# Layer 0 of a streaming encoder: attention steps placed between weight quarters of the second q, k, v round

## The diff under test

Attention is written as a sequence of steps on TensorE, VectorE and ScalarE. Its steps are taken one slot after each weight quarter of the second q, k, v round (12 slots): heads 0 to 5, and the scores of heads 6 and 7. What is left (the last pair's softmax and outputs, and the layer normalisation) is run before the first quarter of the output projection, of which quarters 2 and 3 wait for the layer normalisation's two halves. v is computed with tokens on the partitions (activations as the stationary operand), so that its transposes fall away and ScalarE alone evicts it. The convolution's taps and additions are spread anew over the quarters; at the end of a q or k group VectorE now does them behind the first two sums of the accumulators, and ScalarE behind all its copies; the layer normalisation's sums run by halves of the tokens, its last steps by halves of the channels; GpSimd masks both diagonal blocks of a head in one operation. Some buffers change their place.

```diff
                 if not (is_first(G) and m < 2):
                     act.wait_ge(acc_free, 4 * G + m - 1)
                 nc.scalar.activation(tmp[:, m % 2], acc[:, m, T:2 * T], ACT.Copy).then_inc(tmp_ready, 1)
+
+            def values(here, m):
+
+                if m % 2:
+                    t = m // 2
+                    act.wait_ge(acc_ready, 4 * here.G + 2 * t + 2)
+                    act.wait_ge(rstd_ready, 2)
...
@@ -618,11 +640,10 @@
 
             def visit(here, before, kc):
                 s, i, b, g, G = here.s, here.i, here.b, here.g, here.G
-                if s.name == "out0" and here.starts:
-                    post(before)
-                    before = None
-                    ln_act_steps(act)
-                    fox_act(act)
+                if s.name == "qkv" and i == 1 and b == 0:
+                    steps[0] = fox_act(act)
+                if s.name == "out0b" and here.starts:
...
@@ -658,15 +679,18 @@
                     if here.starts and c == 1 and g.norm is not None and g.kind != "resid" and s.name in NORMED:
                         norm_act(act, g.norm)
                     narrow_act(act, here, c)
-                    if s.name == "qkv":
-                        n = 12 * i + 4 * b + c
-                        if n >= 1:
-                            conv_taps_act(act, ADDS(n - 1), ADDS(n))
+                    if WOVEN(s, i, c):
+                        tick(steps)
+                    if s.name == "qkv" and c < NCH - 1:
+                        conv_taps_act(act, *ADDS(12 * i + 4 * b + c))
                     if c < NCH - 1:
-                        tick(steps, 4 if s.deltanet else 0)
+                        tick(steps, 4 if s.deltanet else WOVEN(s, i, c, 1))
                     else:
-                        in_turn(steps, s.deltanet, lambda m: sums(G, m), split)
-                if s.deltanet and b == len(s.groups) - 1:
+                        in_turn(steps, s.deltanet, lambda m: values(here, m) if g.kind == "fox2" else sums(G, m), split)
+                        if s.name == "qkv":
+                            conv_taps_act(act, *ADDS(12 * i + 4 * b + c))
+                            tick(steps, WOVEN(s, i, c))
+                if (s.deltanet and b == len(s.groups) - 1) or (s.name == "out0b" and here.starts):
                     for _ in steps[0]:
...
+            clock = [0]
+
+            def exps(n):
                 for p in range(2):
-                    act.wait_ge(fx_dve[p], FOX_MAX(n))
+                    act.wait_ge(fx_max, 2 * n + p + 1)
                     for t in range(TT):
                         w = sc[:, p, t, 0:P * (t + 1)]
-                        nc.scalar.activation(w, w, ACT.Exp, bias=mx[:, p, t:t + 1], accum_out=rsum[:, p, t:t + 1])\
-                            .then_inc(fx_act[p], 1)
+                        last = nc.scalar.activation(w, w, ACT.Exp, bias=mx[:, p, t:t + 1], accum_out=rsum[:, p, t:t + 1])
+                    last.then_inc(fx_exp, 1)
+
+            def turned(n):
                 for p in range(2):
-                    act.wait_ge(fx_pe[p], FOX_TR(n))
-                    nc.scalar.activation(pT[:, p], aux[2 * p + 1][:, 0:384], ACT.Copy).then_inc(fx_act[p], 1)
+                    act.wait_ge(fx_turned, 2 * n + p + 1)
+                    nc.scalar.activation(pT[:, p], aux[2 * p + 1][:, 0:384], ACT.Copy).then_inc(fx_copied, 1)
+
+            def high(n):
                 for p in range(2):
...
+            def ln_high(half):
+                cs = slice(4 * half, 4 * half + 4)
+                for c in range(4 * half, 4 * half + 4):
+                    last = nc.scalar.activation(u_sq[:, c], conv[:, c], ACT.Silu, scale=vec[:, LG + c:LG + c + 1],
+                                                bias=vec[:, LB + c:LB + c + 1])
+                last.then_inc(ln_act, 1)
+                act.wait_ge(ln_act, 3 + half)
+                nc.scalar.activation(hs[0][:, 8 + 4 * half:12 + 4 * half, 0, :], u_sq[:, cs], ACT.Copy).then_inc(ln_hi, 1)
+
+            yield from upto(clock, EARLY(2))
+            exps(0)
+            yield from upto(clock, EARLY(4))
+            turned(0)
+            yield from upto(clock, EARLY(5))
+            exps(1)
+            high(0)
+            yield from upto(clock, EARLY(7))
+            turned(1)
+            yield from upto(clock, EARLY(8))
+            high(1)
+            yield from upto(clock, EARLY(10))
+            exps(2)
+            yield from upto(clock, EARLY(12))
+            turned(2)
+            yield from upto(clock, EARLY(13))
+            high(2)
+            exps(3)
+            yield from upto(clock, LATE(13))
+            act.wait_ge(ln_dve, 1)
+            nc.scalar.activation(u_sq[:], conv[:], ACT.Square).then_inc(ln_act, 1)
+            yield from upto(clock, EARLY(14))
+            turned(3)
+            yield from upto(clock, EARLY(15))
+            act.wait_ge(ln_pe, 2)
+            for t in range(TT):
+                last = nc.scalar.activation(rms[:, t * P:(t + 1) * P], aux[2 * t + 1][:, 384:512], ACT.Sqrt,
+                                            bias=eps[:, 0:1], scale=1.0 / 1024)
+            last.then_inc(ln_act, 1)
+            high(3)
+            yield from upto(clock, EARLY(16))
+            act.wait_ge(ln_dve, 3)
+            ln_high(0)
+            yield from upto(clock, LATE(16))
+            ln_high(1)
 
         def gates_act1(act):
             act.wait_ge(gg_dve, 1)
...
@@ -1048,17 +1119,11 @@
                     if here.starts and c == 1 and s.name in NORMED:
                         norm_dve(dve, g.norm)
                     narrow_dve(dve, here, c)
-                    if s.name == "glu" and i == 1 and 4 * b + c >= 2:
-                        conv_taps_dve(dve, 5 * (4 * b + c - 2), 5)
-                    if s.name == "qkv":
-                        n = 12 * i + 4 * b + c
...
                                 conv_step_of(before, q)
                     else:
-                        room(here, before)
-                        dst = place(here)
-                        in_turn(steps, on, lambda m: sums(here, m, dst[:, m]), split)
-                if s.deltanet and b == len(s.groups) - 1:
+                        if g.kind == "fox2":
+                            long_conv(s, i, b, c)
+                        elif s.name in ("glu", "qkv"):
+                            room(here, before)
+                            dst = place(here)
+                            for m in range(GM):
+                                sums(here, m, dst[:, m])
+                                if m == 1:
+                                    long_conv(s, i, b, c)
+                        else:
+                            room(here, before)
+                            dst = place(here)
+                            in_turn(steps, on, lambda m: sums(here, m, dst[:, m]), split)
+                        if s.name == "qkv":
+                            conv_adds_dve(dve, *ADDS(12 * i + 4 * b + c))
+                            tick(steps, WOVEN(s, i, c))
+                if (s.deltanet and b == len(s.groups) - 1) or (s.name == "out0b" and here.starts):
                     for _ in steps[0]:
                         pass
...
+        def fox_dve(dve):
+            clock = [0]
+
+            def biased(n):
+                for p in range(2):
+                    h = 2 * n + p
+                    dve.wait_ge(fx_scores, h + 1)
+                    dve.wait_ge(fox_cp, 2)
...
+                    dve.wait_ge(fx_masked, 2 * n + p + 1)
+                    for t in range(TT):
+                        last = nc.vector.tensor_reduce(mx[:, p, t:t + 1], sc[:, p, t, 0:P * (t + 1)], AX.X, ALU.max,
+                                                       negate=True)
+                    last.then_inc(fx_max, 1)
+
+            def normed(n):
+                for p in range(2):
+                    dve.wait_ge(fx_exp, 2 * n + p + 1)
+                    nc.vector.reciprocal(rinv[:, p], rsum[:, p]).then_inc(fx_recip, 1)
+                for p in range(2):
+                    dve.wait_ge(fx_recip, 2 * n + p + 1)
+                    for t in range(TT):
+                        w = sc[:, p, t, 0:P * (t + 1)]
+                        last = nc.vector.tensor_scalar(w, w, rinv[:, p, t:t + 1], None, ALU.mult)
+                    last.then_inc(fx_normed, 1)
+
+            def low(n):
+                for p in range(2):
+                    h = 2 * n + p
+                    dve.wait_ge(fx_hi, h + 1)
+                    nc.vector.tensor_tensor(hs[0][:, h, 1, :], aux[2 * p + 1][:, 0:T], hs[0][:, h, 0, :].bitcast(F32),
+                                            ALU.subtract).then_inc(fx_lo, 1)
+
+            def ln_low(half):
+                cs, hc = slice(4 * half, 4 * half + 4), slice(8 + 4 * half, 12 + 4 * half)
+                dve.wait_ge(ln_hi, half + 1)
+                nc.vector.tensor_tensor(hs[0][:, hc, 1, :], u_sq[:, cs], hs[0][:, hc, 0, :].bitcast(F32),
```

(236 more changed lines are left out.)

188 lines of the change are left out of this document (69 added, 119 removed).

## The computation

```python
def fox_conformer_mixer(h, w_in, f_bias, conv_w, conv_b, ln_g, ln_b, w_out):
    proj = h @ w_in
    q, k, v, f_logit, glu_val, glu_gate = jnp.split(proj, splits, axis=-1)
    log_f = jax.nn.log_sigmoid(f_logit.astype(jnp.float32) + f_bias.astype(jnp.float32))
    a_out = forgetting_attention(q.reshape(hs), k.reshape(hs), v.reshape(hs), log_f)   # 8 heads of 128
    a_out = a_out.reshape(bsz, seq, FOX_WIDTH)
    u = glu_val * jax.nn.sigmoid(glu_gate)
    u = causal_depthwise_conv(u, conv_w) + conv_b.astype(u.dtype)                      # 31 taps, 1024 channels
    u = jax.nn.silu(layer_norm(u, ln_g, ln_b))
    return jnp.concatenate([a_out, u], axis=-1) @ w_out
```

## Baseline

| | |
|---|---|
| time, median of 3 | 3003.56 us (3003.24 to 3007.61) |
| profiled execution | 3004.09 us, span 3002.6 us |
| PE busy | 2809.5 us (94% of the span) |
| DVE busy | 1901.6 us (63%) |
| ACT busy | 1406.3 us (47%) |
| POOL busy | 540.5 us (18%) |
| mean granted TensorE clock | 0.963 of full speed |
| HBM | 491.64 MB read, 167 GB/s over the span |

### Its profile

One profiled execution on the slowest core, in us unless ns is written; L12 is line 12 of the kernel. 1 busy time (PEld: TensorE's weight loads), 2 busy tenths in 40 slices (PEclk: granted clock), 3 DMA queues, 4 the chain that ended last, 5 costly groups with the idle time before them and its releaser, 6 DMA issues. The chain is left out here.

```text
span 3002.6 us, 43811 instructions
## 1 busy us (share of the span) xinstructions
PE 2809.5 (94%) x15973; PEld 2453.7 (82%) x15973; DVE 1901.6 (63%) x2484; ACT 1406.3 (47%) x2146; POOL 540.5 (18%) x517
## 2 busy tenths in 40 slices
PE   6987789999999999999989988989899999999997
PEld 5876578888888888887878877878788888888886
DVE  4688547556555555777868668675575655555655
ACT  3465435444444444456365463563444444444443
POOL 4000024111110112411011020011150110210214
PEclk8998779999999999999999999999999999999998
DMA  5444125565555555554445354454456555556553
GB/s 173 156 153 128 55 93 187 182 196 184 188 189 193 185 196 166 192 189 145 148 169 172 113 185 142 147 191 143 154 182 196 182 187 191 188 190 191 187 171 110
DMA packets 246088, 502.26 MB, mean 167 GB/s; under 512 B 10919, under 2 KB 11528, under 8 KB 244392
## 3 DMA queue, kind: packets, MB, share of 16 engines
q1 hardware_dynamic: 237232, 473.99, 48.2%
q0 software_dynamic: 5888, 25.79, 2.6%
q10 hardware_dynamic: 2808, 0.38, 0.1%
HBM read 491.64 MB, written 8.49 MB: 167 GB/s over the span
## 5 line engine op out<-in xcount | busy, mean ns | idle before, releaser
L900 DVE TENSOR_TENSOR w_lo<-raw,w_hi 128x1024 fp32r<-128x1024 f32 (+1 forms) x912 | 1150.7, 1296 | 768.5 <-ACT w_hi L551 767.3
L1677 PE MATMUL acc<-xs,w_hi 128*128 128x512 f32 x5248 | 1333.9, 401 | 60.5 <-ACT w_hi L551 21.3
L551 ACT ACTIVATE w_hi<-raw 128x1024 fp32r<-128x1024 f32 (+1 forms) x912 | 905.8, 1036 | 960.3 <-PE acc L1670 952.9
L1677 PEld LDWEIGHTS acc<-xs,w_hi 128*128 128x128 f32 x5248 | 971.6, 192 | 250.6 <-issue 50.3
L1670 PEld LDWEIGHTS acc<-xs,w_lo 128*128 128x128 f32 x5248 | 685.9, 192 | 44.9 <-DVE w_lo L900 12.8
L1670 PE MATMUL acc<-xs,w_lo 128*128 128x256 f32 x5248 | 706.9, 285 | 9.8 <-DVE w_lo L900 9.8
L1677 PE MATMUL acc<-hs,w_hi 128*128 128x512 f32 x1920 | 469.1, 393 | 13.6 <-issue 10.2
L1677 PEld LDWEIGHTS acc<-hs,w_hi 128*128 128x128 f32 x1920 | 352.5, 190 | 81.5 <-issue 11.8
L558 ACT ACTIVATE tmp<-acc 128x256 f32<-128x256 f32 x456 | 172.3, 383 | 298.0 <-PE acc L1670 258.3
L1670 PEld LDWEIGHTS acc<-hs,w_lo 128*128 128x128 f32 x1920 | 251.4, 191 | 12.6
L1670 PE MATMUL acc<-hs,w_lo 128*128 128x256 f32 x1920 | 255.2, 283 | 0.0
(11 more groups left out here) (288 smaller groups left out, 1609.7 us busy)
## 6 DMA issues: line engine op xcount, KB each, us to landing
raw<-in_w_in SPq DMA_DIRECT2D x136, 1024.0 KB, 5.2
raw<-in_w_gate SPq DMA_DIRECT2D x88, 1024.0 KB, 5.2
raw<-in_w_up SPq DMA_DIRECT2D x88, 1024.0 KB, 5.2
raw<-in_w_down SPq DMA_DIRECT2D x64, 1024.0 KB, 5.1
raw<-in_w_out SPq DMA_DIRECT2D x48, 1024.0 KB, 5.1
raw<-in_w_down SPq DMA_DIRECT2D x32, 768.0 KB, 4.5
L<-g_rows POOLq DMA_DIRECT2D x4, 1536.0 KB, 7.5
I<-g_rows POOLq DMA_DIRECT2D x4, 1536.0 KB, 12.0
```

What stands on the lines that cost most here:

```text
L551: nc.scalar.activation(w_hi[:, c % 2, k], raw[:, c, k], ACT.Copy).then_inc(hi_ready, 1)
L900: nc.vector.tensor_tensor(w_lo[:, c % 2, k], raw[:, c, k], w_hi[:, c % 2, k].bitcast(F32), ALU.subtract).then_inc(lo_ready, 1)
L1677: mm(acc[:, m, :], w_hi[:, c % 2, k, cols], r[:, kk], start=kk == 0, stop=end, skip_group_check=True)
```

## Timing with the edit

New time over old: 0.9737, so faster.

The changed kernel takes 2926.92 us (median of 4, 2913.61 to 2930.53) against 3003.4 us before on the same chip: ratio 0.9737, 95% interval 0.9703 to 0.9772. The profiled execution took 2924.83 us with a span of 2923.3 us and a mean granted clock of 0.974. That is 79.3 us less span than before.

What follows compares the result with a forecast made beforehand. The prediction took a serial stretch of 88.6 us without projection matmuls as the bound. Gap -50, second round +19, first round -8 summed to -39 us, from 3003.6 to 2964.6 us; range 2944 to 2986 us in 8 of 10 cases.

Steps and rivals of the forecast that it cites:

- another cause: Group ends: TensorE waits 5 to 7 us for VectorE's sums standing behind the convolution's work, 29 us in all.
- 8 were forecast: First q, k, v round: with the sums ahead of the convolution's work at group ends, 8 us come back.
- 19 more were forecast: Second q, k, v round: taking in attention's steps, it lasts 103 us, 19 us more than before.
- 50 were: Gap from last q, k, v matmul to output projection: 88.6 us before, 38 us left, 50 us off.
- The moved work: Second q, k, v round: of attention's 56.0 us on TensorE, 35 at full clock, 23 us land here.
- 8 us of waits: Second q, k, v round: some 8 us of waits on top of 95 us of TensorE work, 103 us.
- 38 us for the gap: Ahead of the output projection: convolution's end, normalisation (35 us, last third hidden) and last pair leave 38 us.
- The strongest case for slower: Second round's 12 slots: unready steps cost 4 us each, the rest 38 + 10 us; +19, 3022 us; slower 0.05.

## Review

### Why the direction was right and the size half of what came

The forecast was 2964 us with 2944 to 2986 us around it; the time is 2926.92 us, outside on the fast side. The main cause of the gain, and of the miss, is that VectorE now adds the convolution's products in the quarter in which ScalarE makes them: the schedule that does this took 34 us off the kernel by itself, and all of them were lost when only the additions came one quarter later. The prediction saw the waits that this removed, named another cause for them, and counted 8 us for them in the first round.

By stretches, in the profiled executions: the first round lost 17.7 us where 8 were forecast, the second stayed as long as before (-0.3) where 19 more were forecast, and the gap lost 65.9 us where 50 were. Every sign but that of the second round was right, and each term erred to the slow side.

By runs, put in one after the other, three parts make up the 79 us (ratio times 3003.4 us; each ratio has an interval of about 5 us to either side):

- **The convolution's new schedule, 34 us.** Alone in the kernel before it gave a ratio of 0.9888.
- **The rebuilt gap, 23 us.** All of the change but the weaving gave 0.9811, 57 us, of which 34 are the schedule. v's new layout gave nothing by itself (1.000), so this part is the order of normalisation and attention, and what v's layout may add in that order; it was not split further. It shows in the gap, 62.2 us long without the weaving and 88.6 us before.
- **The weaving, 22 us.** The changed kernel with its steps run ahead of the projection took 2949.24 us, with them woven in 2926.92 us.

The shares hang on this order. Taken out last instead, from the changed kernel, the convolution's order is worth less: with late additions and the convolution's work ahead of the copies and sums again, the changed kernel took 2944.14 us, 17 us more (24 us by the stretches of the profiled executions) and not 34.

*The waits at the group ends were put down to the wrong cause.* The prediction said that TensorE waits there because VectorE's sums stand behind the convolution's work, and counted 8 us for putting the sums first in the first round. For that order alone the size was about right: with it, and nothing else, the first round fell from 89.6 to 82.8 us. But the change also moved the additions, which the prediction left out of its sum, and with the whole schedule the first round fell to 73.8 us. The row that names VectorE is only the last link. The view of ScalarE's instructions in the two rounds of the kernel before (142 to 318 us) has the first one, the products on ScalarE, idle for 59.0 us, 58.1 of them until an addition on VectorE:

```profile
L1253 ACT ACTIVATE prod<-u_pad,conv_w 128x256 f32<-128x256 f32 x120 | 51.0, 497 | 59.0 <-DVE conv L1265 58.1 <-POOL u_pad L475 0.9
```

There are two product buffers, and VectorE added a product one quarter after ScalarE had made it; so ScalarE stood still before the next product, and with it, in order, the weight copy or the accumulator copies behind it. The timeline of the kernel before at the end of a k group, whose matmuls ended at 196.5 us:

```profile
198.50 1.22 DVE L1265 TENSOR_TENSOR conv<-conv,prod 128x1024 f32<-128x1024 f32 x1
199.75 1.70 ACT L1253 ACTIVATE prod<-u_pad,conv_w 128x256 f32<-128x256 f32 x4 [3.27 <-DVE conv L1265]
201.36 0.63 ACT L558 ACTIVATE tmp<-acc 128x256 f32<-128x256 f32 x2
201.76 0.75 DVE L906 TENSOR_TENSOR kT<-acc,tmp 128x256 f32<-128x256 f32 x2 [2.04 <-ACT tmp L558]
...
202.33 5.45 PE L1677 MATMUL acc<-xs,w_hi 128*128 128x512 f32 x16 [5.85 <-DVE kT L906]
```

The product waits for the addition, the copy (`tmp`) stands behind the product in ScalarE's program, the sum waits for the copy and the matmul for the sum. With the schedule alone, the copies wait for the group's own matmuls instead, and at this group end the next group starts without a wait (at the four others it waits 1.05 to 2.75 us); ScalarE's next product comes later:

```profile
189.05 0.86 ACT L558 ACTIVATE tmp<-acc 128x256 f32<-128x256 f32 x2 [0.24 <-PE acc L1682]
...
191.17 1.11 PE L1682 MATMUL acc<-xs,w_lo 128*128 128x256 f32 x8
191.67 0.75 DVE L906 TENSOR_TENSOR kT<-acc,tmp 128x256 f32<-128x256 f32 x2
...
192.24 4.27 PE L1689 MATMUL acc<-xs,w_hi 128*128 128x512 f32 x16
...
194.69 1.69 ACT L1265 ACTIVATE prod<-u_pad,conv_w 128x256 f32<-128x256 f32 x4
```

That the lateness is the main cause, and not the place of the work, is shown from two sides. The order at the group ends alone gave 7 us (2998.66 against 3005.85 us), its waits turning up in the middle of the groups, for the weight copy. And the new schedule with nothing but its additions put one quarter later took 3005.71 us: the 34 us were gone, and ScalarE's wait for additions rose from 1.2 to 40.5 us in the two rounds. A small part of that loss is place after all: 4 us of TensorE's waits there come from late additions that stand between VectorE's sums. Whether a third product buffer would have done as well was not tried.

A wait costs more than its length. The 16 first matmuls after the 5.85 us wait took 5.45 us at a granted clock of 0.70, against 3.82 us at 1.00 a quarter later, and the granted clock of the rounds rose from 0.92 and 0.90 to 0.98 each. In the gap of before, where TensorE idled between small steps, it was 0.62 on the mean and 0.50 from 380 to 400 us, the lower of the clock's two levels (1.2 of 2.4 GHz). The Trainium skill ("TensorE: Matmul & The Clock Gate", Part 1, "What's actually happening") states that the throttled state is the default and that activity releases it. These rows fit that: 0.50 between the small steps of the gap, 0.98 in the rounds without the waits.

*The moved work was sized too high.* For the second round the prediction added 72.3 us in which TensorE was busy before, 23 us of moved work and 8 us of waits, 103 us, 19 us more than before. Measured were 84.6 us. Without the woven steps TensorE is busy there for 67.2 us of 69.5, since most of the slow matmuls behind the waits are gone too (with the new schedule alone it was busy for 68.2 us); the steps made 17.4 us of busy time, and the round 15.1 us longer (84.60 against 69.51 us); and no wait came with them. So each of the three terms was 5 to 8 us too high. A pair's scores take 4.1 us in the changed trace, its transposes 0.6 and its outputs 1.2, so that 23 us would be all four pairs; between the round's first and last projection matmul run three pairs' scores and two pairs' rest, 16 us, and the third pair's transposes and outputs and the fourth's scores follow in the gap. Since the schedule had taken about as much out of the round (84.90 to 70.42 us alone), its length did not change: two terms that cancel, not steps that are free.

*The last pair was added to the normalisation, and runs inside it.* The prediction estimated 38 us for the gap: 35 us for the normalisation, of which the last third (12 us) hides behind the projection's first two quarters, with the last pair coming in between. That leaves some 15 us for the last pair. The normalisation does end 35.3 us after the last q, k, v matmul (34.7 before), and 12.6 us of it lie behind the projection's start; but scores, softmax and outputs of the last pairs run between its sums and leave it about as long, so the gap is 22.7 us. The term of 15 us should have been near 0.

*The strongest case for slower* was that a step that is not ready stops TensorE in each slot, 4 us in 12 slots. In the second round TensorE is busy for 84.60 of 84.60 us: no step kept it waiting there. In the projection behind the gap one weight copy did, for 1.6 us.

### What to carry to other kernels

Where TensorE waits at a boundary for the engine that empties its accumulators, follow the wait one engine further: the row that costs may be a third engine's, idle in front of an unrelated operation that stands ahead of the copy in its program. With two buffers between a producer and a consumer, put the consumer's step into the same slot as the producer's, or the producer's whole program waits for it; here one slot's delay cost all of a 34 us gain. When work is moved into another stage, sum the durations of the very operations that land there, and look for what overlaps in the stage that is left.

### What the runs showed of the hardware

GpSimd's mask of 128x256 elements took 0.41 us in all eight cases when the steps ran by themselves, and in five of eight when woven in; in the other three it took 2.84 us. Each of those ran while VectorE worked on the convolution with two inputs in SBUF (timeline of the changed kernel):

```profile
223.47 0.41 POOL L1683 TENSOR_SCALAR_AFFINE_SELECT sc<-sc 128x256 f32<-128x256 f32 x1 [73.87 <-DVE sc L1355]
223.88 1.67 DVE L1304 SCALAR_TENSOR_TENSOR conv<-u_pad,conv_w,conv 128x256 f32<-128x256 f32 x4
224.11 2.84 POOL L1683 TENSOR_SCALAR_AFFINE_SELECT sc<-sc 128x256 f32<-128x256 f32 x1 [0.24 <-DVE sc L1355]
225.46 2.56 DVE L1343 TENSOR_TENSOR conv<-conv,prod 128x1024 f32<-128x1024 f32 x2
```

The Trainium skill ("GPSIMD Engine Reference", 1. Specifications) says that GpSimd shares its SBUF interfaces with VectorE and contends with VectorE's instructions with two SBUF inputs. These rows fit that. Here it cost no time: the mask ends at 226.95 us, and VectorE's maxima, which need it, start behind the convolution's work at 227.95 us.
